# Gates, V rows and page loads on other slots in the expert stage of a hybrid decoder step

**Trace summary.** One profiled execution on the slowest core, in us unless ns is written; L12 is line 12 of the kernel. 1 busy time (PEld: TensorE's weight loads), 2 busy tenths in 40 slices (PEclk: granted clock), 3 DMA queues, 4 the chain that ended last, 5 costly groups with the idle time before them and its releaser, 6 DMA issues.

```text
span 2891.3 us, 36248 instructions
## 1 busy us (share of the span) xinstructions
PE 2426.6 (84%) x11481; PEld 1641.7 (57%) x11481; DVE 2059.6 (71%) x4016; ACT 909.4 (31%) x3596; POOL 1405.3 (49%) x1183
## 2 busy tenths in 40 slices
PE   6999988968989986868999999989999879974343
PEld 3999987854456653445655556555656546542120
DVE  4666887945521138897978878778878769897777
ACT  3430103323320012113443535434444434440110
POOL 1122332210000005776776667757778667776575
PEclk8999998989999998988999999999999999995666
DMA  6325775452045559999989899978989799999987
GB/s 196 96 77 158 209 208 140 125 178 63 8 118 177 167 184 355 398 380 382 349 287 393 296 374 334 353 296 320 392 297 400 260 371 352 352 347 364 399 310 277
DMA packets 375261, 776.45 MB, mean 269 GB/s; under 512 B 48625, under 2 KB 181538, under 8 KB 375033
## 3 DMA queue, kind: packets, MB, share of 16 engines
q0 software_dynamic: 155568, 566.17, 53.1%
q1 hardware_dynamic: 198378, 183.33, 20.1%
q10 hardware_dynamic: 21124, 24.63, 2.6%
HBM read 744.85 MB, written 29.37 MB: 268 GB/s over the span
## 4 chain that ended last, share of the span: by engine, by line
another core or an unknown queue 22%; PE 15%; issue 10%; DMA 6%; SPq 5%; DVE 4%; POOL 1%; ACT 1%; POOLq 0%; DVEq 0%; ACTq 0%
PE mix_pair L2127 9%; DMA mix_u<-in_peer_u,mix_ids 3%; SPq L1990 2%; SPq L1989 2%; SPq L1988 1%; DMA all_shared<-in_peer_keys 1%; DVE mix_u L2610 1%; DVE mix_acc L2510 1%; PE mix_pair L2079 1%; POOL mix_v L2040 1%; PE mix_pair L2142 1%; PE mix_pair L2050 1%; DMA pag_kpe<-in_cache_kpe 1%; DMA chs_keys<-in_peer_keys 1%
## 5 line engine op out<-in xcount | busy, mean ns | idle before, releaser
L2127 PE MATMUL mix_pair<-pag_wx,pag_ckvT 128*128 128x384 f32 (+3 forms) x3072 | 984.8, 469 | 43.0 <-issue 19.0
L2040 POOL DMA_INDIRECT mix_v<-in_peer_v,mix_ids x512 | 654.7, 1279 | 258.3 <-issue 153.6
L2127 PEld LDWEIGHTS mix_pair<-pag_wx,pag_ckvT 128*128 128x128 f32 x3072 | 574.5, 194 | 344.1 <-issue 79.2
L2033 POOL DMA_INDIRECT mix_u<-in_peer_u,mix_ids x512 | 578.9, 1131 | 317.5 <-issue 144.6
L2610 DVE CUSTOM_DVE_ANT_0 mix_u<-mix_u,mix_h 128x1024 f32<-128x1024 f32 x512 | 622.3, 1215 | 147.8 <-DMA mix_u<-in_peer_u,mix_ids 125.4
L2510 DVE SCALAR_TENSOR_TENSOR mix_acc<-mix_v,mix_coef,mix_acc 128x1024 f32<-128x1024 f32 x452 | 578.0, 1279 | 0.0
L2334 ACT ACTIVATE mix_pair<-mix_pair 128x128 f32<-128x128 f32 x1024 | 270.0, 264 | 500.4 <-PE mix_pair L2127 279.5
L386 POOL CAST inp_w_hi<-inp_w 128x1024 fp32r<-128x1024 f32 x73 | 113.2, 1551 | 369.5 <-DMA inp_w<-in_w_in 292.1
L2334 ACT ACTIVATION_READ_ACCUMULATOR mix_pair<-mix_pair 128x1 f32 x1024 | 191.8, 187 | 0.0
L2016 POOL IOTA mix_count_i<- 128x16 int32 x1 | 0.1, 135 | 378.7 <-POOLq L88 378.7
L2142 PE MATMUL mix_pair<-mix_v,mix_diag 128*128 128x512 f32 x224 | 117.8, 652 | 55.5 <-ACT mix_diag L2351 32.1
(11 more groups left out here) (520 smaller groups left out, 3994.6 us busy)
## 6 DMA issues: line engine op xcount, KB each, us to landing
inp_w<-in_w_in SPq DMA_DIRECT2D x72, 512.0 KB, 4.9
pag_ckv<-in_cache_ckv SPq DMA_DIRECT2D x88, 256.0 KB
mrg_w_ada<-in_w_ada SPq DMA_DIRECT2D x8, 2048.0 KB, 10.1
chs_wq<-in_peer_wq SPq DMA_DIRECT2D x11, 1024.0 KB
all_shared<-in_cache_ckv SPq DMA_DIRECT2D x40, 256.0 KB
keep_proj<-stp_out ACTq DMA_DIRECT2D x32, 260.0 KB
ada_w_ada<-in_w_ada SPq DMA_DIRECT2D x4, 2048.0 KB, 9.4
stp_st<-in_state_ssm POOLq DMA_DIRECT2D x8, 1024.0 KB, 7.1
```

The source lines that it names most:

```text
L2033: pool.indirect_dma_start(u[:, x % UR, :], None, u_rows, bass.IndirectOffsetOnAxis(at, 0)).then_inc(u_in[x % UR], 16)
L2040: pool.indirect_dma_start(v[:, y % VR, :], None, v_rows, bass.IndirectOffsetOnAxis(at, 0)).then_inc(v_in[y % VR], 16)
L2127: last = pe.matmul(to, ckvT[:, g % 2, k, :], wx[:, k, lo:hi], start=(k == 0), stop=(k == KL - 1))
```

**Timings so far.**

| | us |
|---|---|
| median of 3 runs | 2893.21 (2867.49 to 2898.13) |
| the profiled execution, its own time | 2893.06 |
| its span in the profile | 2891.3 |

**Computes.**

```python
def mla_keys(ckv, kpe, w_uk, g_k):
    k_nope = jnp.einsum('...c,chd->...hd', ckv, w_uk)
    k_pe = jnp.broadcast_to(kpe[..., None, :], k_nope.shape[:-1] + (D_ROPE,))
    return rms_norm(jnp.concatenate([k_nope, k_pe], axis=-1), g_k)
...
    def one_seq(args):                       # sample attention
        qi, ckv_i, kpe_i, pages = args
        ckv_all = jnp.concatenate([cache_ckv[pages].reshape(past, D_LATENT), ckv_i], axis=0)
        kpe_all = jnp.concatenate([cache_kpe[pages].reshape(past, D_ROPE), kpe_i], axis=0)
        k = mla_keys(ckv_all, kpe_all, w_uk, g_k)
        sc = jnp.einsum('qhd,khd->hqk', qi, k).astype(jnp.float32) * scale
        sc = jnp.where(mask[None], sc, -jnp.inf)
        p = jax.nn.softmax(sc, axis=-1).astype(ckv_all.dtype)
        o_lat = jnp.einsum('hqk,kc->qhc', p, ckv_all)
        return jnp.einsum('qhc,chv->qhv', o_lat, w_uv)
...
    def one_block(hb):                       # expert mixer, 128 tokens
        qh = (hb @ wq).reshape(TOK_BLOCK, PEER_HEADS, D_KEY)
        s1 = jnp.einsum('thd,hnd->thn', qh[..., :half], keys1).astype(jnp.float32)
        s2 = jnp.einsum('thd,hnd->thn', qh[..., half:], keys2).astype(jnp.float32)
...
        ids = jnp.take_along_axis(cid, j, axis=-1)
        g = jax.nn.softmax(top_s, axis=-1).astype(hb.dtype)
        act = jax.nn.gelu(jnp.einsum('thkd,td->thk', u_tab[ids], hb), approximate=False)
        return jnp.einsum('thk,thkd->td', g * act, v_tab[ids])
```

**Modification.** The gates of a group of four are multiplied in 7 slots after the group's first U row instead of 5; the diagonal that TensorE needs for its V rows is made 5 slots after the U row instead of 3; V rows are gathered 4 slots behind the U rows instead of 2 and added 8 slots behind instead of 6. SyncE loads each page only when VectorE has taken the U row of the slot that lies 14 slots ahead of the page's own slot, beside the wait for a free place in the ring.

```diff
-LAG, BEHIND = 6, 2
+LAG, BEHIND = 8, 4
 PAGE_LAG = 5
 FIRST_PAGE, PAGE_SPAN = 62, 376
+PAGE_AHEAD = 14
...
             for g in range(PAGES):
                 if g >= NPG:
                     sp.wait_ge(weighed, (g - NPG) // NT + 1)
+                ahead = page_slot[g] - PAGE_AHEAD
+                sp.wait_ge(u_used[ahead % UR], ahead // UR + 1)
...
-                if x - 3 >= 0 and x - 3 in pe_index:
-                    y = x - 3
+                if x - 5 >= 0 and x - 5 in pe_index:
+                    y = x - 5
                     d = pe_index[y]
                     act.wait_ge(weighted, y // GS + 1)
...
-                if x >= GS + 1 and (x - GS - 1) % GS == 0:
-                    g = (x - GS - 1) // GS
+                if x >= GS + 3 and (x - GS - 3) % GS == 0:
+                    g = (x - GS - 3) // GS
```

**Outcome.** Run time went up by 1.7%.

| | before | after |
|---|---|---|
| median, 10 runs each, one chip | 2888.66 us (2867.49 to 2909.04) | 2980.55 us (2921.64 to 3292.52) |
| profiled execution, its span | 2891.3 us | 2915.0 us |

The ratio after to before is 1.0166, 95% interval 1.0105 to 1.0227. It leaves out runs more than 1.5% above the fastest of their kernel, six of the ten after the change (among them 3292.52 us, at a clock of 0.74 over the whole run), while the medians count all and put the loss at 3.2%. The profiled execution was the quickest one after, so its trace shows the small end of the loss. The kernel became slower, and its times spread more.

The account below looks back on a forecast made before the run. The prediction took TensorE's work as the floor, with TensorE and the DMA holding each other up in turn. Gains of 30 and 12 us less a 3 us cost gave 39 us less: 2854 us, range 2800 to 2905 us.

Parts of the forecast that it names:

- a third of the gate waits: At the gates, VectorE's 88.4 us of waits for ScalarE's gelu nearly vanish; a third, 30 us, counted as gain.
- The floor: Where pages and experts share the loop, TensorE's work is the floor; some 90 us of its idle time winnable at most.
- Paced pages: Paced page loads keep out of the gathers' way; TensorE's 37.0 us of page waits shrink by perhaps a third, 12 us.
- V rows two slots later: At the kernel's end, later V rows cost two gathers, about 3 us.
- The rival named in the prediction: Pages landing in 10 us or more stall TensorE 2 us in 31 groups: about 2940 us; slower by over 1%: 0.15.

**Why the prediction was wrong.**

The forecast was a gain of 39 us; the change made the kernel 1.7% slower (interval 1.05 to 2.27%), some 48 us, and 92 us by the medians.

**The main cause is the later gates and V rows, not the paced pages.** With gates and V rows two slots later and the page loads untouched, the kernel was 1.2% slower on one chip (0.6 to 1.8%) and 1.6% on another (1.2 to 2.0%), 34 and 46 us; with the page loads paced 14 slots ahead and nothing else changed the ratio was 1.0002. Of the two shifts, V rows later alone cost 0.45% (0.09 to 0.82%), and gates one slot later alone 0.01% (-0.33 to 0.35%). The rest, some 0.8 to 1.2% as a difference between chips, comes only with gates two slots later on top of later V rows; which of the two steps it needs was not run.

**The step that failed: a third of the gate waits was counted as time, and the shifts were given almost no price.** The prediction took 88.4 us in which VectorE waited at the gates for ScalarE's gelu, and let a third of it, 30 us, through as gain. The waits did nearly vanish, to 0.8 us. But VectorE is not what sets the pace of the page stretch (from the first page turned to the last). Its other waits, U rows, the search's exponential and the softmax, rose from 134.2 to 245.2 us, more than the 98.5 us that the gates gave up in all. The prediction named U rows and the softmax as places where the wait would go, and still let 30 us through. A run with gates one slot later alone settles the size: the wait was down to 11.2 us and the ratio was 1.0001, an interval of some 10 us to either side. The term is nothing that could be measured, not 30. And the two shifts together, priced at 3 us for the kernel's end, cost the 34 to 46 us above, nearly all of the 48 us.

**The floor was named rightly, and the loss can be read on it.** The prediction called TensorE's work the floor, with at most some 90 us of its idle time to be won. Each row below is the page stretch of one kernel: us, PE busy, PEld, DVE, ACT, POOL, PEclk, DMA share, GB/s. The number of matmuls is the same but for lost records, so stretch less PE is what TensorE stood idle. First the kernel before and after the change, on one chip:

```profile
1309.00:2569.00 1260.00, 1174.11 (x4427) 732.78 (x4428) 1024.46 (x2070) 562.25 (x2922) 885.94 (x737) 0.96 0.93 342
1309.00:2588.00 1279.00, 1186.32 (x4421) 733.48 (x4422) 1028.96 (x2072) 561.75 (x2916) 878.42 (x737) 0.96 0.91 337
```

The stretch grew by 19 us, 6.8 us of it more idle time (85.9 to 92.7 us) and 12.2 us more busy time; what follows the last page grew by 4.7 us. So none of the idle time was won. Then, on another chip, paced pages alone at 14 slots and both shifts alone:

```profile
1319.00:2553.00 1234.00, 1163.57 (x4431) 728.75 (x4432) 1026.06 (x2072) 561.80 (x2924) 868.28 (x737) 0.97 0.94 349
1310.00:2551.00 1241.00, 1163.75 (x4424) 727.67 (x4425) 1025.59 (x2066) 563.44 (x2925) 897.46 (x736) 0.97 0.94 347
```

In order, gates one slot later; V rows alone (both on one chip); both shifts; the whole change; the pacing alone at 12 slots (these three on one chip); the whole change at 12 slots (on the chip of the two rows above):

```profile
1315.00:2538.00 1223.00, 1159.01 (x4430) 724.58 (x4430) 1028.42 (x2062) 564.36 (x2929) 875.61 (x735) 0.98 0.94 351
```

```profile
1309.00:2533.00 1224.00, 1161.46 (x4427) 728.61 (x4428) 1022.18 (x2067) 565.69 (x2923) 883.71 (x735) 0.97 0.95 351
```

```profile
1320.00:2571.00 1251.00, 1169.83 (x4426) 729.09 (x4427) 1025.58 (x2066) 563.45 (x2926) 894.13 (x735) 0.97 0.93 344
```

```profile
1316.00:2570.00 1254.00, 1175.51 (x4424) 733.11 (x4424) 1024.22 (x2066) 564.83 (x2923) 876.91 (x736) 0.96 0.93 343
```

```profile
1311.00:2634.00 1323.00, 1195.00 (x4430) 742.60 (x4431) 1021.43 (x2071) 564.33 (x2928) 858.72 (x737) 0.94 0.90 327
```

```profile
1310.00:2653.00 1343.00, 1202.25 (x4422) 745.27 (x4422) 1024.83 (x2069) 561.37 (x2909) 852.74 (x738) 0.94 0.88 321
```

In these last six, idle time goes 64.0, 62.5, 81.2, 78.5, 128.0, 140.8 us, and the busy time rises with it while the clock falls. From the first of them to the last TensorE stands idle 76.8 us more and is busy 43.2 us more for the same work: with each microsecond of stall go about 0.56 us of slower matmuls. Each row is one execution, some of them the quickest of their kernel, and the chips differ: TensorE stood idle longer in the kernel before than in the rows of both shifts, which were taken elsewhere, so what an edit did can be read only between rows of one chip. VectorE's busy time, 1021 to 1029 us in all ten, has no say in it.

The granted clock shows the second part. Three neighbouring stretches of the kernel after the change, the same columns:

```profile
1851.00:1866.00 15.00, 12.58 (x51) 8.03 (x49) 11.45 (x22) 1.95 (x13) 11.64 (x12) 1.00 1.01 390
1866.00:1881.00 15.00, 11.97 (x36) 7.53 (x37) 6.67 (x12) 9.21 (x42) 4.57 (x5) 0.77 0.57 210
1881.00:1896.00 15.00, 15.00 (x60) 9.94 (x59) 13.56 (x35) 6.46 (x38) 11.95 (x11) 1.00 1.00 364
```

TensorE stood idle for 5.45 us, from 1863.6 to 1869.0 us. In the stretch that holds the end of this stall the mean clock was 0.77, part of the time at the lower of its two levels (1.2 of 2.4 GHz). Six matmuls of one form took 2.98 us there and 1.60 us in the busy stretch behind it (start, us; in brackets the wait before):

```profile
1869.03 1.25 PE L2130 MATMUL mix_pair<-pag_wx,pag_ckvT 128*128 128x264 f32 x2 [5.45 <-ACT mix_raw L2339]
1870.73 2.98 PE L2130 MATMUL mix_pair<-pag_wx,pag_ckvT 128*128 128x264 f32 x6
1881.82 1.60 PE L2130 MATMUL mix_pair<-pag_wx,pag_ckvT 128*128 128x264 f32 x6
```

The Trainium skill says in "TensorE: Matmul & The Clock Gate", section "What's actually happening", that the throttled clock is the default and activity releases it; the trace agrees, with 0.77 in the stretch with the stall and 1.00 in the busy one.

**Paced pages were worth nothing that could be measured, not 12 us.** The prediction let a third of TensorE's 37.0 us of page waits go. They contained 18.6 us for page 0, which it did not take apart. What was left behind page 0 fell from 18.4 to 11.9 us in the traces before and after, but that was no work of the pacing: with the pacing it was 11.9, 21.1 and 25.2 us in three traces, without it 8.6, 8.6, 16.2, 18.4 and 20.5 us in five. The whole kernel with the pacing alone did not gain (1.0002, at best 0.33%, some 9 us).

**V rows two slots later: about 3 us at the end, and perhaps more in all.** The prediction gave two gathers, about 3 us, to the kernel's end. From the last page turned to the end the traces show 2.7 us more with both shifts than with paced pages alone, 4.7 us more after the change than before, and 6.6 us more with V rows alone later than with gates alone later, each pair on one chip. Over the whole kernel, V rows later alone cost 0.45% of 2860 us, about 13 us, with an interval from 3 to 23.

**The rival named in the prediction was a true mechanism at the wrong size.** It said that the last page of a group comes too late if it lands in 10 us instead of 5, that TensorE then stalls 2 us in each of 31 groups, and that the kernel takes 2940 us; the stalls alone come to 62 us. The 5 us shared 85 us among 16 pages, which is no landing time, and the batch was all but landed in 45 us (4.67 of 4.72 MB between 1835 and 1880 us). By the packets in the traces a page took a median of 9.1 us from issue to last packet before the change and 5.3 us after, so 5 us was near the truth for a paced page by luck. At 14 slots TensorE found pages late (11.9 us in 8 waits of at most 2.6 us behind the first page), without a cost that could be measured. At 12 slots, gates and V rows as before, it waited 116.5 us in 24 waits, 18.8 us of it for page 0, and the kernel was 2.8% slower (2.3 to 3.3%). With 22 slots and the shifts kept, the kernel was still 1.8% slower, so the lead is not what made this change slow.

**What stays open.** Why TensorE stands idle more when gates and V rows come later is not shown. The extra stalls are spread over many small waits, for drained banks, the softmax's sums and its own issue; no run took one of them away alone. The one that grew most from before to after is the wait until ScalarE had copied a bank's scores out, from 6.8 to 24.0 us; in the trace with both shifts that took 2891.23 us it was 10.3 us. The first row is before, the second after:

```profile
PE mix_pair L2127 <- ACT mix_raw L2336: 6.8, 4, 2.8
PE mix_pair L2130 <- ACT mix_raw L2339: 24.0, 6, 7.0
```

A stop of the gathers at the ring of V rows was a candidate: GpSimd waited 101.4 us there after the change and 47.0 before. On one chip it waited 93.4 us with the whole change and 44.1 us with both shifts alone, and the medians of the two were 2905.55 and 2905.22 us, so this wait does not set the time. A larger ring was not tried. Nor were the parts run beside the runs of the result: six of those ten took over 1.5% longer than the traced one, and whether pages 14 slots ahead, close to the 12 that cost 2.8%, add to their loss is not shown.

**What to carry to other kernels.**

A wait of an engine that does not set the pace is no budget: before a term is given to it, ask which wait of the pacing engine it ends, and count only that. Where several engines walk one loop in order, giving one of them slack can move its stops to the next hand-over, as here; a run of the slack alone, at the smallest step that removes the wait, tells its worth (here a wait of 88.4 us, 11.2 us with gates one slot later, for nothing). A just-in-time load needs its lead tested on both sides: 14 slots was free by itself and 12 cost 2.8%.

**What the runs showed of the hardware.**

The cost of a TensorE stall here was about one and a half times its length, by the idle and busy times above, and the clock accounts for it: from the first to the last of those six rows the mean granted clock fell from 0.98 to 0.94, 4%, and the busy time of the same matmuls rose by 3.7%. And page loads got fewer bytes than the gathers beside them, though not fewer packets. These are the queues of the gathers (q0) and of the page loads (q1) while a batch of 16 pages was loading before the change, 1835 to 1880 us:

```profile
q0 software_dynamic: 3420, 12.44, 72.3%
q1 hardware_dynamic: 4530, 4.67, 30.3%
```

The two shares add up to about the whole time of the DMA engines. A page's packets held about 1.0 KB on average and a gather's 3.6 KB. The Trainium skill says in "DMA: Bandwidth & Descriptors", section "SWDGE vs HWDGE vs iDMA", that a DMA engine goes round its queues and changes between them at packet boundaries; these counts fit that, with 4530 packets to 3420, but do not show that the queues took strict turns.
